# Expert weights laid out in 8 KB runs per partition in a routed expert layer

## The diff under test

A partition now holds consecutive rows of an expert's matrix: 8 rows of gate and up (16 KB, of which a chunk is one half), 4 rows of down (also 16 KB). Before, a chunk's partition held 4 rows of 2 KB (gate, up) or 2 rows of 4 KB (down) that lie 128 rows apart. So the rows that each matmul contracts are others, and what is multiplied with them has to be in the same order: the norm writes `hn2`, and the gate writes `hid`, in such an order that a transpose of 128 neighbouring columns gives the rows that a partition holds. The router's weights are loaded in that order as well. No instruction is added or left out.

```diff
         def expert_chunk(e, c):
 
             w = (expert_w_gate, expert_w_up, expert_w_down)[c // 2]
-            rows = w.shape[2] // 2
-            return w[0, bass.ds(e, 1), (c % 2) * rows:(c % 2 + 1) * rows, :].rearrange("o (k p) n -> p (o k) n", p=P)
+            half = w.shape[2] // P // 2
+            rows = w[0, bass.ds(e, 1), :, :].rearrange("o (p k) n -> p (o k) n", p=P)
+            return rows[:, (c % 2) * half:(c % 2 + 1) * half, :]
...
+        def in_order(m, k):
+
+            return m.rearrange("p (q k) -> p q k", k=k)
+
+        def dealt_out(m, k):
+
+            return m.rearrange("p (k q) -> p q k", k=k)
...
-                 (router[:, :, 0:NG], router_group_w[0].rearrange("(k p) n -> p k n", p=P)),
-                 (router[:, :, NG:], router_expert_w[0].rearrange("(k p) n -> p k n", p=P)),
+                 (router[:, :, 0:NG], router_group_w[0].rearrange("(p k) n -> p k n", p=P)),
+                 (router[:, :, NG:], router_expert_w[0].rearrange("(p k) n -> p k n", p=P)),
...
-                dve.scalar_tensor_tensor(out=hn2[:, t % 2, :], in0=h[:, ORDER[t], :], scalar=rs2[:, t:t + 1],
-                                         in1=gffn[:, :], op0=ALU.mult, op1=ALU.mult).then_inc(hn2_ready, 1)
+                dve.scalar_tensor_tensor(out=dealt_out(hn2[:, t % 2, :], KD), in0=in_order(h[:, ORDER[t], :], KD),
+                                         scalar=rs2[:, t:t + 1], in1=in_order(gffn[:, :], KD), op0=ALU.mult,
+                                         op1=ALU.mult).then_inc(hn2_ready, 1)
...
-                dve.tensor_tensor(hid[:, :], bank(1), gact[:, :], ALU.mult).then_inc(hid_done, 1)
+                dve.tensor_tensor(dealt_out(hid[:, :], F // P), in_order(bank(1), F // P), in_order(gact[:, :], F // P),
+                                  ALU.mult).then_inc(hid_done, 1)
```

## What the kernel has to compute

```python
h = h + mix @ w_out[l]
hn = rms_norm(h, norm_ffn_g[l])
...
g_logits = (xt @ wg).astype(jnp.float32) + bg.astype(jnp.float32)
...
e_logits = ((xt @ we).astype(jnp.float32) + be.astype(jnp.float32)).reshape(T, N_GROUPS, EXPERTS_PER_GROUP)
...
hg = lax.ragged_dot(xs, w_gate, sizes)     # w_gate, w_up: 32 x 1024 x 512
hu = lax.ragged_dot(xs, w_up, sizes)
ys = lax.ragged_dot(jax.nn.silu(hg) * hu, w_down, sizes)   # w_down: 32 x 512 x 1024
```

## Baseline

| | us or share |
|---|---|
| median of three runs | 1343.95 us |
| span of the profiled execution | 1342.0 us |
| busy, whole span | PE 87%, DVE 64%, ACT 51%, POOL 30% |
| first matmuls of the down product, first and last of 33 tiles, in the chain of waits | at 645.12 and 1296.34 us |
| the same in five tiles in a row | at 873.24, 892.96, 912.92, 932.77 and 952.52 us |
| chain that ended last, by engine | PE 76%, DVE 9%, issue 5%, DMA 4%, POOL 3%, ACT 3% |
| DMA busy share and rate, 900 to 1000 us | 0.95, 355 GB/s |
| `hid` written by VectorE (L1114) | 684 ns, 33 times |
| `hn2` written by VectorE (L966) | 1276 ns, 8 times |
| load of a gate, an up and a down chunk, 700 to 1290 us, median from issue to landing | 8.1, 9.1 and 6.4 us |

### One profiled run, no edit

The page is one execution under the profiler, slowest core; times in us unless marked ns, Lnnn a source line. Parts: engine busy times, 40 slices in busy tenths (PEclk is TensorE's granted clock), DMA queues, the critical chain, the costliest instruction groups (busy, mean ns, idle before and its releaser), DMA issues.

```text
span 1342.0 us, 15278 instructions
## 1 busy us (share of the span) xinstructions
PE 1164.7 (87%) x5248; PEld 912.2 (68%) x5249; DVE 853.9 (64%) x819; ACT 686.6 (51%) x829; POOL 409.3 (30%) x454
## 2 busy tenths in 40 slices
PE   5999999999999899913999898998998998999970
PEld 4888888645656688812777776777777777777750
DVE  5322166655567332274778786887887887887856
ACT  5222211343466312130767776687787777777640
POOL 4056089622157300160112221232232321312210
PEclk9999999955799699955999998999999999999995
DMA  8111110300000310140898998999999988989839
GB/s 284 59 48 47 50 29 1 126 0 0 1 1 1 126 47 32 66 169 26 316 330 313 355 333 298 333 362 347 365 348 347 357 326 314 355 296 325 322 137 375
DMA packets 117257, 267.33 MB, mean 199 GB/s; under 512 B 15073, under 2 KB 15713, under 8 KB 117217
## 3 DMA queue, kind: packets, MB, share of 16 engines
q1 hardware_dynamic: 106272, 245.82, 50.3%
q0 software_dynamic: 9792, 16.80, 3.5%
q10 hardware_dynamic: 1152, 4.19, 0.8%
HBM read 259.96 MB, written 25.69 MB: 213 GB/s over the span
## 4 chain that ended last, share of the span: by engine, by line
PE 76%; DVE 9%; issue 5%; DMA 4%; POOL 3%; ACT 3%; POOLq 0%; DVEq 0%; SPq 0%; ACTq 0%
PE ps L1373 10%; PE ps L1246 10%; PE ps L1248 10%; PE ps L1247 10%; PE ps L1221 7%; PE ps L1147 6%; PE ps L1378 4%; PE ps L1157 4%; PE ps L1159 4%; PE ps L1158 4%; PE ps L1241 3%; DMA ew_raw<-in_expert_w_down 2%; DVE hid L1114 2%; ACT actT_hi L596 1%; POOL rp L492 1%
## 5 line engine op out<-in xcount | busy, mean ns | idle before, releaser
L1097 DVE TENSOR_TENSOR ew_lo<-ew_raw,ew_hi 128x2048 fp32r<-128x2048 f32 x193 | 433.6, 2288 | 79.6 <-ACT ew_hi L596 79.6
L596 ACT ACTIVATE ew_hi<-ew_raw 128x2048 fp32r<-128x2048 f32 x198 | 369.2, 1916 | 61.7 <-DMA ew_raw<-in_expert_w_down 58.4
L1246 PE MATMUL ps<-ew_hi,xT_hi 128*128 128x512 f32 x528 | 206.7, 392 | 2.5 <-DVE xT_lo L1102 2.5
L1248 PE MATMUL ps<-ew_hi,xT_lo 128*128 128x512 f32 x528 | 206.5, 391 | 0.0
L1247 PE MATMUL ps<-ew_lo,xT_hi 128*128 128x512 f32 x528 | 206.4, 391 | 0.0
L574 POOL DMA_INDIRECT expert_rows<-y,idx x33 | 64.2, 1944 | 243.0 <-DVE y L1122 243.0
L1157 PE MATMUL ps<-w_hi,hn_lo 128*128 128x512 f32 x320 | 125.7, 393 | 1.2 <-DVE w_lo L815 1.2
L1159 PE MATMUL ps<-w_hi,hn_hi 128*128 128x512 f32 x320 | 125.1, 391 | 0.0
L1158 PE MATMUL ps<-w_lo,hn_hi 128*128 128x512 f32 x320 | 125.1, 391 | 0.0
L1373 PE MATMUL ps<-ew_hi,actT_hi 128*128 128x512 f32 x264 | 112.8, 427 | 10.0 <-ACT actT_hi L596 10.0
L1246 PEld LDWEIGHTS ps<-ew_hi,xT_hi 128*128 128x128 f32 x528 | 99.7, 189 | 23.6 <-issue 2.9
(11 more groups left out here) (235 smaller groups left out, 1966.3 us busy)
## 6 DMA issues: line engine op xcount, KB each, us to landing
ew_raw<-in_expert_w_gate SPq DMA_DIRECT2D x66, 1024.0 KB, 8.1
ew_raw<-in_expert_w_up SPq DMA_DIRECT2D x66, 1024.0 KB, 9.1
ew_raw<-in_expert_w_down SPq DMA_DIRECT2D x66, 1024.0 KB, 6.4
w_raw<-in_w_in SPq DMA_DIRECT2D x40, 256.0 KB, 2.7
yin<-expert_rows SPq DMA_DIRECT2D x8, 1024.0 KB, 12.0
xin<-in_x SPq DMA_DIRECT2D x8, 512.0 KB, 8.1
wo_raw<-in_w_out SPq DMA_DIRECT2D x1, 4096.0 KB, 12.8
h<-in_x SPq DMA_DIRECT2D x8, 512.0 KB, 6.7
```

The costliest lines, as they stand in the source:

```text
L596: return nc.scalar.activation(dst, src, ACT.Copy)
L1097: dve.tensor_tensor(ew_lo[:, c, :], ew_raw[:, c, :], ew_hi[:, c, :].bitcast(F32), ALU.subtract)\
L1246: pe.matmul(dst, hi, w_hi, start=first, stop=False)
L1248: return pe.matmul(dst, lo, w_hi, start=False, stop=last)
```

## Timing with the edit

The edit cost 1.6% of the run time.

The change makes the kernel slower: 1363.01 us median (1358.13 to 1365.86, 4 runs) against 1343.36 us (1342.03 to 1346.14, 4 runs), a ratio of 1.016 with a 95% interval of 1.0122 to 1.0198. A ratio is worked out from the fast runs of one set, in which a kernel is compared with the kernel before, so it need not be the quotient of two medians. The profiled execution has a span of 1356.4 us against 1342.0.

What follows compares the result with a forecast made beforehand. The prediction took TensorE in the expert loop to be bound by waits for `hid` behind late down chunks; 9 us from down chunks and 8 us from long tiles made -17 us: 1327 us, range 1309 to 1341.

Steps and rivals of the forecast that it cites:

- Where the kernel is bound: Loop over experts: TensorE waits for `hid`, 44.1 us in 29 tiles; a down chunk's landing is on the path.
- I expect the same durations: Norm and `hid` writes, now with a stride: claimed to take as long as before, so no time added.
- the way to the other side: Strided write makes `hid` take twice its 0.68 us in all 33 tiles: +22 us, 1357 us; slower given 0.06.
- A down chunk gains 0.2 to 0.3 us: Down chunk loads: 0.2 us without backlog, taken as 0.3 us a tile with shorter backlog; 33 tiles, 9 us gained.
- Packets cheaper in the bulk: Weight loads in the loop: six chunks take 14.3 us of a 19.8 us tile instead of 17.2.
- Somewhat less than half of what the long tiles cost comes back, -8 us: Tiles over 19.8 us, some 18 us in all from late down chunks and lower clock: 8 us expected back.

## Review

### Why the prediction was wrong

I forecast 1327 us and a gain; the kernel took 1363.01, 20 us more than before. The main cause is that the change lengthens two links of a ring that is already as long as a tile. That ring runs from TensorE's release of the first down chunk through its load, ScalarE's and VectorE's splits and the gated product `hid` to the next down product. `hid`, written with a stride, takes 1.02 us instead of 0.68, and the down chunk arrives about 0.3 us later in packets of 8 KB. With the strided `hid` alone the kernel took 1354.78 us (ratio to the kernel before 1.0102, 0.9999 to 1.0205), with the 8 KB loads alone 1353.85 us (1.0078, 1.0033 to 1.0123); the usual tile (the median time from one tile's first down load to the next's) went from 19.83 to 20.24 and 20.17 us, and with both to 20.51 us. With down and `hid` put back and the rest of the change kept, the usual tile was 19.84 us and the kernel took 1327.28 us, less than before (ratio 0.9895, 0.9856 to 0.9934).

- **Where the kernel is bound: right.** I said that the landing of the first down chunk and then `hid` set TensorE's pause, 1.47 us in a tile. In four kernels with a longer `hid`, a later first down chunk or both, the usual tile grew by the sum of the two, within 0.1 us. In a fifth, whose packets have the size of before but skip every second row, that chunk comes 1.9 us later and the down product also runs partly at the lower clock; there the sum is 0.37 us short of the 23.91 us measured.
- **"I expect the same durations" for the strided writes: the step that failed first.** Nothing in the profile supported it. `hid` went from 684 to 1025 ns (x1.5) and `hn2` from 1276 to 2072 ns. The first is on the path 33 times, about 11 us; the second delayed the first down product by less than 0.7 us. I had named this as the way to the other side, at twice the time and 22 us. The Trainium skill ("SBUF — State Buffer", section "Door 1: The DMA port swizzle") has SBUF lines of 16 bytes, with a penalty for each access that goes to a new line. Here neighbouring float32 results go 512 bytes apart, and the trace agrees: the two writes take 50 and 62% longer.
- **A down chunk gains 0.2 to 0.3 us: wrong in sign.** I worked it out from packets in a long stream: a 4 KB packet takes 162 ns, a straight line gives 300 ns for 8 KB. The chunk that matters starts on an idle queue. In the records of single packets of the first down chunks that start so (22 before, 29 after) the first quarter takes on average 0.28 us each at 4 KB and 0.61 us at 8 KB, and the whole chunk 3.39 and 3.51 us (medians). From issue to ScalarE's start it is 4.90 us before and 5.16 us after. With only the down chunk put back to 4 KB and `hid` to its plain write it is 4.93 us. So the straight line holds in the stream (the median 8 KB packet takes 309 ns), but not for the first packets. The packet records account for 0.12 of the 0.26 us; where the rest arises, and why the first packets are slow at either size, stays open. Packet size and place in memory changed together here, so the size alone is not shown to be the cause.
- **Packets cheaper in the bulk: right in sign, less than half in size.** Per MB of transfer the queue's time in the loop went from 0.842 x 590 x 16 / 181.91 = 43.7 us of engine time to 0.773 x 590 x 16 / 178.90 = 40.8, 7% less; my 14.3 us for 17.2 in a tile meant 17% less. In the packet records an 8 KB packet takes 333 ns on average where I put 300. (For 2 KB my own sum gives 89 ns, not 90 to 95; the records have 90.)
- **Somewhat less than half of what the long tiles cost comes back, -8 us: the size came out, the reason is not shown.** Beyond 31 usual tiles the loop spent 16.7 us before and 8.8 us in the change, 7.9 us less. (The change has 10 tiles over 21 us where there were 7, but its usual tile is itself 0.68 us longer.) That is one profile of each: with the 8 KB loads alone it was 18.5 us, and in the kernel before with only GpSimd's gather issued earlier, which is not measurably faster, 9.7 us. So the change does not show that larger packets did it. In the kernel with 8 KB packets for gate and up only, down and `hid` as before, it was 0.1 us: the mean tile is 19.84 us instead of 20.37, the granted clock in the loop 1.00 instead of 0.98. So the idea of the change is worth 1% on gate and up, and was lost through down and `hid`. That this kernel's 1327.28 us is also my number is luck: I had put half of the gain on a shorter usual tile, and all of it came from the long ones. That the lighter load on the DMA engines keeps the tiles even fits the rows, but is argued, not shown.
- **What I did not look at: GpSimd's scatter and gather.** Their packets did not change, but they land 1.3 to 1.8 us later (10.2 and 9.7 us, 8.4 before). Between them GpSimd copies indices, in two copies per tile, and these now mostly meet VectorE's splits: their medians are 1.40 and 2.25 us instead of 0.18 for both. In the change TensorE waits 29.7 us in all for the gathered rows. With the gather issued ahead of the wait for the scatter, the change takes 1349.33 us (ratio 1.004, 1.0004 to 1.0075, against 1.016), while the same order in the kernel before gives 0.9987 (0.9943 to 1.003). The size lies between the 4.8 us by which the loop is shorter in the profiles and the some 16 us between the two ratios. It is thus the second cause, and its size is open. It matters only on top of the longer links: with gate and up alone in the new layout TensorE waits 19.8 us for rows, and the usual tile is still 19.84 us.

The Trainium skill ("DMA: Bandwidth & Descriptors", section "Queues, rings and completion order") says that each DMA engine goes round its queues and changes only at packet boundaries, a packet there being a group of descriptors, typically 9 to 17. If the pieces that the profile counts here are those descriptors, a turn of the queue of weight loads can be longer with pieces of 8 KB than of 2 KB. The scatter's later landing agrees with it: 10.0 to 10.2 us in all kernels with 8 KB pieces, 8.3 to 8.4 in those with the loads of before; no run here changed the size alone. For the gather the moment of its issue counts more: issued first, it lands at 4.3 us beside the same 8 KB pieces.

### What to carry to other kernels

Before pricing a transfer by its rate, find out whether the transfer that is on the path starts on an idle queue: there its landing counts, not the stream's rate, and a layout with larger packets can make it later. A change of layout has to be paid somewhere by a strided access; look for that access in the chain of waits, and put it where there is slack (here `hn2`), never in a ring that closes at the length of the loop (here `hid`). When a change has parts that can stand alone, ask the trace for each which ring it enters: here the new layout for gate and up alone wins 1%, and all parts together lose 1.6%.

### What the runs showed of the hardware

- A float32 `tensor_tensor` of 128x512 from PSUM and SBUF took 684 ns with a plain output and 1025 ns with an output stride of 512 bytes; a `scalar_tensor_tensor` of 128x1024 took 1276 ns and 2072 ns.
- Packets of the same 4 KB that skip every second row made the first down chunk arrive after 6.76 us instead of 4.90; the kernel, which also had the strided writes, took 8% longer than the one before and 6.6% longer than the change. In its loop a 4 KB packet took 208 ns on average (176 before), while the 2 KB packets, which skip every second row too, took no longer (87 ns, 90 before).
- A copy of 128x1 int32 on GpSimd takes 0.18 us, and up to 2.3 us when VectorE's split (both inputs in SBUF) is under way. Beside the VectorE instruction that takes one of its two inputs from PSUM (`actT_lo`) it stayed at 0.18 us. The Trainium skill ("SBUF — State Buffer", section "Who interferes with whom") has a VectorE instruction with two SBUF inputs contend with a GpSimd instruction that reads SBUF; that is the case of this split and this copy, and the durations agree.
- After a pause of some 3.5 us in the slowest kernel the down product of 16 matmuls took 5.44 us instead of 3.93: the granted clock was 0.50 (1.2 GHz) from 900 to 906 us and 1.00 (2.4 GHz) from 907 us, and the product ran from 903.08 to 908.51 us.
